# The experts' weights read in another order of rows, in a two-layer encoder step

## The chip, the cores and the metric

The kernel runs on one core of one Trainium2 chip. All data is float32. The metric is the device time of one execution in microseconds (us). The engines are named PE (TensorE, matrix products), PEld (its weight loads, which run beside the products), DVE (VectorE), ACT (ScalarE), POOL (GpSimd) and SP (SyncE, which issues most transfers). Sixteen DMA engines move data between the HBM and the on-chip memory SBUF, whose 128 partitions hold one row of a tile each.

## The reference, cut to what matters

Each of the two layers has a mixer and then a mixture of experts: 32 experts, of which every token takes two. The change touches the weights of these experts alone. One block of tokens `xb` of an expert `e` is computed so:

```python
D_MODEL, D_EXPERT, N_EXPERTS = 1024, 512, 32
# moe_w1, moe_w3: (DEPTH, N_EXPERTS, D_MODEL, D_EXPERT)
# moe_w2:         (DEPTH, N_EXPERTS, D_EXPERT, D_MODEL)
def expert_block(args):
    xb, e = args
    return (jax.nn.silu(xb @ w1[e]) * (xb @ w3[e])) @ w2[e]
```

The rows of `w1[e]` and `w3[e]` are summed over the 1024 elements of a token, and the rows of `w2[e]` over the 512 elements of the gated product. Both sums may be taken in any order of rows, as long as the other factor has the same order.

## The kernel before

The kernel is a row of phases, each with one program for every engine. `phase_experts` runs once per layer (its loop over e goes over the 32 experts) and is where the change is; a phase `phase_more` behind it takes experts with more than 128 tokens, and in this run its loop body is not entered.

**The plan of loads.** `make_plan` (line 289) lists every large weight of the whole program in the order in which it is used. SP works the list off in `load` (line 199), each entry into the next slot of a ring of six slots of 8 KB in each partition (`RING`, `UNIT`). Before an entry is issued, SP waits until the entry that held the slot has been used, which for the experts is the end of DVE's subtraction on it (`lo_ready`). So the ring is always six entries deep, and SP stands at that wait whenever a slot has not come free. SP runs ahead of the phase: the first six entries of a layer's experts are read during the phases before.

**An expert is six units of one megabyte.** `expert_units` gives their order: the two halves of `w1`, then the two halves of the expert before's `w2`, then the two halves of `w3`. An up unit (w1, w3) is half of a 1024x512 matrix, a down unit (w2) half of a 512x1024 matrix. Each is 2048 floats in each of the 128 partitions.

**Where the rows go.** For an up matrix, partition p holds rows 8p to 8p+7, and half `a` is rows 8p+4a to 8p+4a+3. In the HBM a half is 128 pieces of 8 KB, each followed by a gap of 8 KB (the other half). For a down matrix, half `a` puts rows 256a+p and 256a+128+p in partition p: two pieces of 4 KB, and all 256 pieces together are one megabyte without a gap.

**Precision by splitting.** A product in full precision is made of three: each weight unit is split by ACT into a rounded part (`wh`, line 2186) and by DVE into the rest (`wl`, line 2231), and likewise each token block (`xh`, `xl`, `gh`, `gl`). PE then takes high x high, low x high and high x low (`product`, line 236, whose matrix product is line 240). The buffers of split weights hold six units.

**The token block must have the same order of rows.** PE turns the gathered 128x1024 block of tokens into eight 128x128 pieces by eight transposes (line 2124): piece k has the columns k, k+8, k+16, ... (`x[:, e % 2, k:D:KT]`, a step of eight floats, 32 bytes), so that its row p belongs to matrix row 8p+k. The gated product is turned in four pieces of 128 neighbouring columns (line 2139, step of one float).

**PE's order in one expert:** the first half of w1, the four gate transposes of the expert before, the second half of w1, the 24 down products of the expert before, the eight token transposes of the next expert, and both halves of w3. That is 72 products 512 columns wide and 12 transposes. POOL gathers the next expert's tokens and scatters the results, on another DMA queue.

Of the kernel before, what the change touches and what calls it, by code (L numbers as in the profile page):

```python
# [14 lines left out]
P = 128  # L15
D = 1024
KT = D // P
# [14 lines left out]
DE = 512  # L32
# [17 lines left out]
K_ID, K_U, K_SU, K_ONE = 0, P, 2 * P, 3 * P  # L50
# [96 lines left out]
class Prog:  # L147


    def __init__(self, nc, ctx, io):  # L150
        self.nc, self.ctx, self.io = nc, ctx, io
        self.cst = ctx.enter_context(nc.sbuf_tensor("cst", [P, K_END], F32))
        self.ring = ctx.enter_context(nc.sbuf_tensor("ring", [P, RING * UNIT], F32))
        self.eps = ctx.enter_context(nc.sbuf_tensor("eps", [P, 1], F32))
        self.silu = ctx.enter_context(nc.sbuf_tensor("silu_c", [P, KT, 32], F32))
        self.arrived = [ctx.enter_context(nc.semaphore(f"arrived{j}")) for j in range(RING)]
        self.free_when = {}
        self.chains = {e: ctx.enter_context(nc.semaphore(f"chain_{e}")) for e in ("act", "dve", "pool")}
        self.chained = {e: 0 for e in self.chains}
        self.n_load = 0  # L160
        self.phase_sems = []
        self.place(make_plan(io))
# [72 lines left out]
def product(nc, out, terms, first=True, last=True):  # L235


    for n, (lh, ll, rh, rl) in enumerate(terms):
        for m, (a, b) in enumerate(((lh, rh), (ll, rh), (lh, rl))):
            ins = nc.tensor.matmul(out, a, b, start=first and n + m == 0, stop=last and n == len(terms) - 1 and m == 2)  # L240
    return ins
# [37 lines left out]
def kview(w, a, b):  # L279
    return w[:, a:b].rearrange("(p k) n -> p k n", k=KT)  # L280


def expert_units():

    steps = [[(e, 0)] * (e < NE) + [(e - 1, 2)] * (e > 0) + [(e, 1)] * (e < NE) for e in range(NE + 1)]
    return [(e, k, a) for step in steps for e, k in step for a in range(2)]


def make_plan(g):
    plan = []  # L290
    ada = lambda m: (kview(g["ada_w"][m // 6 // 2, m // 6 % 2], 512 * (m % 6), 512 * (m % 6) + 512), (P, KT, 512))
    plan += [ada(m) for m in range(MOD_FIRST)]
    w = g["ab_w_in"][0]
    cols = [(0, 512), None, (C_QKV, C_QKV + 512), (C_QKV + 512, C_QKV + 1024), (C_QKV + 1024, C_GA),
            (C_GV, C_LR), (C_GR, C_QKV), (C_GG, C_GG + 512)]
    for i, ab in enumerate(cols):
        if ab:
            plan.append((kview(w, *ab), (P, KT, ab[1] - ab[0])))
        else:
            plan.append(([kview(w, C_LR, C_GR), kview(w, C_GA, C_GG)], (P, KT, GLR + 2 * NH)))  # L300
        plan += [ada(m) for m in mod_after(i)]
    plan += [ada(m) for m in range(MOD_LATE, 24)]
    wo = g["ab_w_out"][0].rearrange("(k p) n -> p k n", p=P)
    plan += [(wo[:, :, 512 * j:512 * j + 512], (P, KT, 512)) for j in range(2)]

    def moe(l):
        for e, k, a in expert_units():
            if k < 2:
                w = (g["moe_w1"], g["moe_w3"])[k][l, e]
                plan.append((kview(w, 0, DE)[:, 4 * a:4 * a + 4, :], (P, KT // 2, DE)))  # L310
            else:
                plan.append((g["moe_w2"][l, e].rearrange("(j p) n -> p j n", p=P)[:, 2 * a:2 * a + 2, :], (P, 2, D)))
    moe(0)
    w = g["mla_w_in"][0]
    plan += [(kview(w, 0, QR), (P, KT, QR)), (kview(w, QR, QR + KVR + ROPE), (P, KT, KVR + ROPE))]
    w = g["mla_w_uq"][0].rearrange("(k p) n -> p k n", p=P)
    plan += [(w[:, :, 768 * j:768 * j + 768], (P, QR // P, 768)) for j in range(2)]
    plan.append((g["mla_w_ukv"][0].rearrange("(k p) n -> p k n", p=P), (P, KVR // P, 2048)))
    wo = g["mla_w_out"][0].rearrange("(k p) n -> p k n", p=P)
    plan += [(wo[:, :, 512 * j:512 * j + 512], (P, KT, 512)) for j in range(2)]  # L320
    moe(1)
    return plan

# [19 lines left out]
def mod_after(i):  # L343

    m = MOD_FIRST + sum(MOD_AFTER[0:i])
    return range(m, m + MOD_AFTER[i])
# [1711 lines left out]
def phase_experts(g, l, rt):  # L2058
# [4 lines left out]
    nc, io = g.nc, g.io  # L2063
# [4 lines left out]
    with ExitStack() as ctx:  # L2068
# [3 lines left out]
        x, y = sb("x", [P, 2, D]), sb("y", [P, 2, D])  # L2072
        xh, xl = sb("xh", [P, 2, KT, P], F32R), sb("xl", [P, 2, KT, P], F32R)
        wh, wl = sb("wh", [P, BUFS, UNIT], F32R), sb("wl", [P, BUFS, UNIT], F32R)
        s, gm = sb("s", [P, DE]), sb("gm", [P, DE])
        gh, gl = sb("gh", [P, DE // P, P], F32R), sb("gl", [P, DE // P, P], F32R)
        px, p1, p3, pg, py = ps("px", [P, KT, P]), ps("p1", [P, DE]), ps("p3", [P, DE]), ps("pg", [P, DE // P, P]), ps("py", [P, 2, 512])
# [9 lines left out]
        with nc.Block() as block:  # L2087
            @block.sync
            def _(sp):
                g.stream(sp, base + len(order))  # L2090
# [26 lines left out]
            @block.tensor  # L2117
            def _(pe):
                def take_rows(e):
                    pe.wait_ge(x_here[e % 2], 16 * (e // 2 + 1))  # L2120
                    if e:
                        pe.wait_ge(xl_ready, e)
                    for k in range(KT):
                        last = nc.tensor.transpose(px[:, k, :], x[:, e % 2, k:D:KT], g.c(K_ID, P))  # L2124
                    last.then_inc(tx_done, 1)

                def up(out, e, k, a):
                    u = index[e, k, a]
                    pe.wait_ge(lo_ready, u + 1)
                    h, lo = part(wh, u), part(wl, u)  # L2130
                    product(nc, out, [(xh[:, e % 2, 4 * a + q, :], xl[:, e % 2, 4 * a + q, :], h[:, q, :], lo[:, q, :])
                                      for q in range(4)], a == 0, a == 1).then_inc(unit_done, 1)

                def gate_transposes(e):
                    pe.wait_ge(gm_ready, e + 1)
                    if e:
                        pe.wait_ge(gl_ready, e)
                    for q in range(DE // P):
                        last = nc.tensor.transpose(pg[:, q, :], gm[:, q * P:(q + 1) * P], g.c(K_ID, P))  # L2139
                    last.then_inc(tg_done, 1)  # L2140

                def down(e):
                    pe.wait_ge(gl_ready, e + 1)
                    if e:
                        pe.wait_ge(y_ready, e)
                    for a in range(2):
                        u = index[e, 2, a]
                        pe.wait_ge(lo_ready, u + 1)
                        h, lo = part(wh, u), part(wl, u)
                        for c in range(2):  # L2150
                            cols = slice(512 * c, 512 * c + 512)
                            last = product(nc, py[:, c, :], [(gh[:, 2 * a + q, :], gl[:, 2 * a + q, :], h[:, q, cols], lo[:, q, cols])
                                                             for q in range(2)], a == 0, a == 1)
                        last.then_inc(unit_done, 1)

                take_rows(0)
                for e in range(NE + 1):
                    if e < NE:
                        pe.wait_ge(xl_ready, e + 1)
                        if e:  # L2160
                            pe.wait_ge(s_ready, e)
                        up(p1[:], e, 0, 0)
                    if e:
                        gate_transposes(e - 1)
                    if e < NE:
                        up(p1[:], e, 0, 1)
                    if e:
                        down(e - 1)
                    if e + 1 < NE:
                        take_rows(e + 1)  # L2170
                    if e < NE:
                        if e:
                            pe.wait_ge(gm_ready, e)
                        up(p3[:], e, 1, 0)
                        up(p3[:], e, 1, 1)
# [791 lines left out]
```

## Time and profile before

| | |
|---|---|
| time, median of 3 runs | 2395.77 us (2395.77 to 2396.71) |
| span of the profiled execution, first to last instruction | 2393.5 us |
| mean granted clock of PE | 0.908 of full |
| PE busy | 1992.2 us (83%) |
| DVE busy | 1591.7 us (67%) |
| ACT busy | 1287.2 us (54%) |
| moved by DMA | 560.52 MB, of which 384 loads of 1024 KB are the experts' |

The profiled execution is one of its own, and its own time is the span in the table, 2.3 us below the median of the timed runs. In the page's picture of 40 slices of 59.8 us, the two stretches in which every engine's digit is high and the DMA moves 360 to 385 GB/s are the two expert stages, about 690 to 1260 us and 1750 to 2320 us. Together they are nearly half the time. "L2186" is line 2186 of the kernel; "idle before" is time in which an engine stood still ahead of an instruction, and the name behind the arrow is what ended it. A name such as `ex_wh` is a tile of `phase_experts`, and `ring<-in_moe_w` a load of an expert's weights.

### The profile page before, as it was taken

What the parts mean: (1) busy time and instruction counts of PE and PEld (TensorE: products, weight loads), DVE (VectorE), ACT (ScalarE), POOL (GpSimd) and SP (SyncE); (2) the same over time, 40 slices, a digit from 0 to 9 for tenths busy, and PEclk for the clock granted to TensorE, in tenths of its full rate; (3) what the DMA queues carried; (4) which work ended last, traced back from release to release, by engine and by line L of the source; (5) the groups of instructions that cost most, each with busy time, mean ns of one, the idle gap of its engine ahead of it and who ended that gap; (6) DMA issues with size and microseconds to landing.
All of it is one profiled execution on the core that took longest, in us unless ns stands there. A gap on an engine that the chain in (4) does not pass through costs nothing. (4 is left out here: it accounts for less than half of the span.)

```text
span 2393.5 us, 33476 instructions
## 1 busy us (share of the span) xinstructions
PE 1992.2 (83%) x13496; PEld 1649.8 (69%) x13496; DVE 1591.7 (67%) x1745; ACT 1287.2 (54%) x1417; POOL 213.3 (9%) x278
## 2 busy tenths in 40 slices
PE   3699976775859999999992778898679999999990
PEld 2699846775848888888881535557568888888870
DVE  3164156557568888888984325764568888888874
ACT  2146422223337777777771533442257777877763
POOL 0121101200011111111100000000011111111100
PEclk7899998997869999999996798999779999999995
DMA  9454203265248999999995140005169999999965
GB/s 335 144 178 142 102 15 124 101 221 177 110 162 322 367 372 375 375 385 368 364 350 208 55 173 1 1 1 173 75 225 374 368 367 366 367 367 368 373 241 178
DMA packets 160283, 560.52 MB, mean 234 GB/s; under 512 B 34189, under 2 KB 40362, under 8 KB 126978
## 3 DMA queue, kind: packets, MB, share of 16 engines
q1 hardware_dynamic: 139714, 538.14, 61.0%
q0 software_dynamic: 20416, 20.22, 2.4%
q8 instruction: 110, 1.80, 0.3%
q14 instruction: 43, 0.35, 0.0%
HBM read 556.84 MB, written 50.70 MB: 254 GB/s over the span
## 5 line engine op out<-in xcount | busy, mean ns | idle before, releaser
L2231 DVE TENSOR_TENSOR ex_wl<-ring,ex_wh 128x2048 fp32r<-128x2048 f32 x384 | 867.7, 2288 | 113.9 <-ACT ex_wh L2186 113.9
L2186 ACT CAST ex_wh<-ring 128x2048 fp32r<-128x2048 f32 x384 | 712.5, 1909 | 0.0
L240 PE MATMUL ex_p<-ex_wh,ex_xh 128*128 128x512 f32 x1024 | 414.9, 405 | 8.3 <-DVE ex_xl L2236 8.3
L240 PE MATMUL ex_p<-ex_wl,ex_xh 128*128 128x512 f32 x1024 | 402.8, 393 | 0.0
L240 PE MATMUL ex_p<-ex_wh,ex_xl 128*128 128x512 f32 x1024 | 402.2, 393 | 0.0
L240 PEld LDWEIGHTS ex_p<-ex_wh,ex_xh 128*128 128x128 f32 x1024 | 194.7, 190 | 46.1 <-DVE ex_xl L2236 9.9
L240 PEld LDWEIGHTS ex_p<-ex_wl,ex_xh 128*128 128x128 f32 x1024 | 194.3, 190 | 42.9
L240 PEld LDWEIGHTS ex_p<-ex_wh,ex_xl 128*128 128x128 f32 x1024 | 194.9, 190 | 36.9
L240 PE MATMUL ex_py<-ex_wh,ex_gh 128*128 128x512 f32 x512 | 199.4, 389 | 2.8 <-DVE ex_gl L2252 2.8
L240 PE MATMUL ex_py<-ex_wl,ex_gh 128*128 128x512 f32 x512 | 199.7, 390 | 0.0
L240 PE MATMUL ex_py<-ex_wh,ex_gl 128*128 128x512 f32 x512 | 199.2, 389 | 0.0
L2100 POOL DMA_INDIRECT yrow<-ex_y,put x64 | 64.5, 1008 | 1026.2 <-ACT ex_y L2221 1010.4
L2199 ACT CAST ex_gh<-ex_pg 128x512 fp32r<-128x512 f32 x64 | 37.6, 588 | 154.4 <-PE ex_pg L2139 154.4
L2221 ACT COPY ex_y<-ex_py 128x1024 f32<-128x1024 f32 x64 | 65.0, 1016 | 90.8 <-PE ex_py L240 90.8
L240 PEld LDWEIGHTS ex_py<-ex_wh,ex_gh 128*128 128x128 f32 x512 | 96.3, 188 | 23.3 <-DVE ex_gl L2252 3.3
L240 PEld LDWEIGHTS ex_py<-ex_wl,ex_gh 128*128 128x128 f32 x512 | 96.1, 188 | 20.0
L240 PEld LDWEIGHTS ex_py<-ex_wh,ex_gl 128*128 128x128 f32 x512 | 96.1, 188 | 20.0
L2236 DVE TENSOR_TENSOR ex_xl<-ex_px,ex_xh 128x1024 fp32r<-128x1024 f32 x64 | 78.4, 1225 | 33.5 <-ACT ex_xh L2193 33.5
L240 PE MATMUL ab_z<-ab_hh,ab_wh 128*128 128x288 f32 (+3 forms) x272 | 80.1, 294 | 4.4 <-DVE ab_wl L272 4.4
L2124 PEld LDWEIGHTS ex_px<-cst,ex_x 128*128 128x128 f32 x512 | 67.7, 190 | 22.2 <-DMA ex_x<-hrow,take 17.2
L2124 PE MATMUL ex_px<-cst,ex_x 128*128 128x128 f32 x512 | 68.7, 278 | 16.9 <-DMA ex_x<-hrow,take 16.9
L240 PE MATMUL ab_z<-ab_hh,ab_wl 128*128 128x288 f32 (+3 forms) x272 | 79.5, 292 | 0.0
(451 smaller groups left out, 3537.7 us busy)
## 6 DMA issues: line engine op xcount, KB each, us to landing
ring<-in_moe_w SPq DMA_DIRECT2D x384, 1024.0 KB, 7.2
ring<-in_ada_w SPq DMA_DIRECT2D x24, 2048.0 KB, 9.6
ring<-in_ab_w_in SPq DMA_DIRECT2D x7, 2048.0 KB, 9.1
cb_y<-yrow SPq DMA_DIRECT2D x16, 512.0 KB, 9.7
xres<-x SPq DMA_DIRECT2D x12, 512.0 KB, 2.6
x<-xres SPq DMA_DIRECT2D x12, 512.0 KB, 9.5
ring<-in_ab_w_out SPq DMA_DIRECT2D x2, 2048.0 KB, 10.8
ring<-in_mla_w_out SPq DMA_DIRECT2D x2, 2048.0 KB, 13.8
```

The costliest lines, as they stand in the source:

```text
L240: ins = nc.tensor.matmul(out, a, b, start=first and n + m == 0, stop=last and n == len(terms) - 1 and m == 2)
L2100: pool.indirect_dma_start(out=io["yrow"], out_offset=bass.IndirectOffsetOnAxis(ap=rt.put[:, e:e + 1], axis=0), in_=y[:, e % 2, :], in_offs ...
L2124: last = nc.tensor.transpose(px[:, k, :], x[:, e % 2, k:D:KT], g.c(K_ID, P))
L2186: nc.scalar.copy(part(wh, u), g.view(base + u)).then_inc(hi_ready, 1)
L2199: nc.scalar.copy(gh[:], pg[:]).then_inc(gh_ready, 1)
L2221: nc.scalar.copy(y[:, (e - 1) % 2, :].rearrange("p (a n) -> p a n", a=2), py[:]).then_inc(y_ready, 1)
L2231: nc.vector.tensor_tensor(part(wl, u), g.view(base + u), part(wh, u).bitcast(F32), ALU.subtract).then_inc(lo_ready, 1)
L2236: nc.vector.tensor_tensor(xl[:, e % 2], px[:], xh[:, e % 2].bitcast(F32), ALU.subtract).then_inc(xl_ready, 1)
```

## The change

It touches three places. In the plan, a half of an up matrix is now rows 512a to 512a+511, and partition p holds the four rows 512a+4p to 512a+4p+3: 8 KB in each partition, and the next partition's piece follows at once, so that the half is one megabyte without a gap. A half of a down matrix has the same 256 rows as before, but partition p now holds the neighbours 256a+2p and 256a+2p+1: 128 pieces of 8 KB in place of 256 of 4 KB. To fit, token piece k now takes every fourth column (step 16 bytes) of one half of the block, and gate piece q every second column (step 8 bytes) of one half of the product. No instruction is added, taken away or moved: on every engine the same operations stand in the same order with the same shapes, except that the 128 loads of down halves have one run per partition in place of two.

```diff
+def up_rows(k):
+
+    at = D // 2 * (k // 4) + k % 4
+    return slice(at, D // 2 * (k // 4 + 1), KT // 2)
+
+
+def down_rows(q):
+
+    at = DE // 2 * (q // 2) + q % 2
+    return slice(at, DE // 2 * (q // 2 + 1), 2)
...
         for e, k, a in expert_units():
             if k < 2:
                 w = (g["moe_w1"], g["moe_w3"])[k][l, e]
-                plan.append((kview(w, 0, DE)[:, 4 * a:4 * a + 4, :], (P, KT // 2, DE)))
+                rows = w[D // 2 * a:D // 2 * (a + 1), :]
+                plan.append((rows.rearrange("(p k) n -> p k n", k=KT // 2), (P, KT // 2, DE)))
             else:
-                plan.append((g["moe_w2"][l, e].rearrange("(j p) n -> p j n", p=P)[:, 2 * a:2 * a + 2, :], (P, 2, D)))
+                rows = g["moe_w2"][l, e][DE // 2 * a:DE // 2 * (a + 1), :]
+                plan.append((rows.rearrange("(p j) n -> p j n", j=2), (P, 2, D)))
...
                     for k in range(KT):
-                        last = nc.tensor.transpose(px[:, k, :], x[:, e % 2, k:D:KT], g.c(K_ID, P))
+                        last = nc.tensor.transpose(px[:, k, :], x[:, e % 2, up_rows(k)], g.c(K_ID, P))
...
                     for q in range(DE // P):
-                        last = nc.tensor.transpose(pg[:, q, :], gm[:, q * P:(q + 1) * P], g.c(K_ID, P))
+                        last = nc.tensor.transpose(pg[:, q, :], gm[:, down_rows(q)], g.c(K_ID, P))
```

`phase_more` keeps its own order of rows.

## Rows read from the trace of the kernel before

**Rows 1.** The page's slices over the whole span, 59.8 us each.
```profile
PE   3699976775859999999992778898679999999990
...
GB/s 335 144 178 142 102 15 124 101 221 177 110 162 322 367 372 375 375 385 368 364 350 208 55 173 1 1 1 173 75 225 374 368 367 366 367 367 368 373 241 178
```
**Rows 2.** Busy time by stretch: the middle of the first expert stage.
```profile
core 0: us, PE busy (x) PEld busy (x) DVE busy (x) ACT busy (x) POOL busy (x), PEclk, DMA share, GB/s
...
800.00:1200.00 400.00, 400.00 (x1888) 330.48 (x1887) 357.81 (x204) 312.04 (x225) 44.55 (x44) 1.00 0.99 372
```
**Rows 3.** Waits of SP's queue in 800 to 1200 us: total, times, longest.
```profile
SPq L210 <- DVE ex_wl L2231: 352.0, 135, 4.2
```
**Rows 4.** Waits of ACT, the same stretch.
```profile
ACT ex_gh L2199 <- PE ex_pg L2139: 52.2, 23, 2.3
ACT ex_y L2221 <- PE ex_py L240: 27.6, 22, 1.3
ACT ex_s L2215 <- PE ex_p L240: 8.2, 23, 0.4
```
**Rows 5.** ACT's weight casts, whole span: count, busy us, mean ns, idle before.
```profile
L2186 ACT CAST ex_wh<-ring 128x2048 fp32r<-128x2048 f32 x384 | 712.5, 1909 | 0.0
```
**Rows 6.** Timeline of ACT over one expert: start us, us, instruction.
```profile
901.24 1.01 ACT L2221 COPY ex_y<-ex_py 128x1024 f32<-128x1024 f32 x1 [1.25 <-PE ex_py L240]
...
903.05 5.52 ACT L2186 CAST ex_wh<-ring 128x2048 fp32r<-128x2048 f32 x3
...
911.33 1.92 ACT L2186 CAST ex_wh<-ring 128x2048 fp32r<-128x2048 f32 x1
...
919.05 1.02 ACT L2221 COPY ex_y<-ex_py 128x1024 f32<-128x1024 f32 x1 [1.25 <-PE ex_py L240]
```
**Rows 7.** Timeline of DVE, same expert.
```profile
905.00 4.49 DVE L2231 TENSOR_TENSOR ex_wl<-ring,ex_wh 128x2048 fp32r<-128x2048 f32 x2 [0.58 <-ACT ex_wh L2186]
...
910.01 2.29 DVE L2231 TENSOR_TENSOR ex_wl<-ring,ex_wh 128x2048 fp32r<-128x2048 f32 x1
```
**Rows 8.** The ring's loads in 800 to 1200 us.
```profile
DMA to landing us min/median/max: 5.9/7.2/9.8
```
**Rows 9.** DMA in stretches with a backlog: 1297 to 1307 us, and issues of 1391 to 1411 us.
```profile
1297.00:1307.00 10.00, 0.00 (x0) 0.00 (x0) 8.91 (x8) 2.91 (x3) 0.00 (x0) 0.50 1.03 414
...
GB/s 0 0 43 123 117 190 418 399 430 424 510 426 393 475 393 442 393 442 475 393 303 401 385 393 389 385 393 393 389 393 369 381 385 389 389 393 385 393 389 393
...
ring<-in_mla_w_ukv SPq DMA_DIRECT2D x1, 2048.0 KB, 10.1
```
**Rows 10.** Timeline of PE: transposes at full clock, step 1, 8 and 1.
```profile
568.41 1.03 PE L1851 MATMUL out_tp<-cst,ab_o 128*128 128x128 f32 x8
...
901.04 1.04 PE L2124 MATMUL ex_px<-cst,ex_x 128*128 128x128 f32 x8
...
910.15 0.66 PE L2139 MATMUL ex_pg<-cst,ex_gm 128*128 128x128 f32 x4
```
**Rows 11.** Transposes by line: ns of one, min/median/max.
```profile
L2124 PEld LDWEIGHTS ex_px<-cst,ex_x x512: 185/189/231, 686.8 to 2301.3; 128*128 128x128 f32 x171
...
L2139 PEld LDWEIGHTS ex_pg<-cst,ex_gm x256: 137/140/143, 712.7 to 2325.1; 128*128 128x128 f32 x128
```
**Rows 12.** PE's wait for a transfer in 660 to 760 us.
```profile
PE ex_px L2124 <- DMA ex_x<-hrow,take: 8.0, 1, 8.0
```
**Rows 13.** A stretch without weight traffic, and product starts there and with traffic.
```profile
717.00:723.00 6.00, 6.00 (x26) 4.88 (x26) 2.87 (x2) 4.20 (x3) 0.00 (x0) 0.97 0.03 12
...
720.28 0.39 PE L240 MATMUL ex_py<-ex_wh,ex_gh 128*128 128x512 f32 x1
720.50 0.39 PE L240 MATMUL ex_py<-ex_wh,ex_gl 128*128 128x512 f32 x1
...
914.99 0.39 PE L240 MATMUL ex_py<-ex_wh,ex_gl 128*128 128x512 f32 x1
915.22 0.39 PE L240 MATMUL ex_py<-ex_wl,ex_gh 128*128 128x512 f32 x1
```

## The prediction, made before the changed kernel was run

> **What bounds the kernel now.** I read the page's slices first, for where the time is. The 13th to 21st and the 31st to 39th slice are the two expert stages: PE is at 9 in every one, and the traffic is 360 to 385 GB/s in most [rows 1]. No other part of the program reads an expert's weights except for six loads ahead of each stage, so the change lives there.
>
> The busy times of 400 us out of the first stage come next. PE is busy 400.00 of 400.00 us at a granted clock of 1.00, the DMA engines are at a share of 0.99 and 372 GB/s, DVE is at 89% and ACT at 78% [rows 2]. Two resources look full, and the reader has to see which of them is waited for. A share of 0.99 says that an engine nearly always had a packet in work; it does not say that somebody was short of data.
>
> The waits settle it. SP, which issues the loads, stands 352.0 of the 400 us at "slot free" (135 loads, 2.6 us each) [rows 3]: the ring is refilled at the pace at which DVE frees it. ACT is the first reader of a weight unit. All its waits in the stretch are for PE (52.2 + 27.6 + 8.2 = 88.0 us, which is what is left of 400 beside its 312 busy) and none is for a transfer [rows 2, 4]. Over the whole span its 384 weight casts have 0.0 us of idle time before them [rows 5]. PE's list of waits in the same 400 us is empty. So the stage is paced by PE: one expert takes 919.05 - 901.24 = 17.81 us [rows 6], and 64 of them are 1140 us.
>
> How far are the loads from mattering? The first cast of a group of three starts at 903.05 and each takes 5.52/3 = 1.84 us, so the third starts at 906.73 [rows 6]; DVE ends its subtraction on that unit at 910.01 + 2.29 = 912.30 [rows 7]. The slot's next load is issued then and its cast comes one expert after the old one, at 906.73 + 17.81 = 924.54: 12.2 us for the load. For the single cast at 911.33, subtracted at once, and for the first of the three (903.05, subtracted by 905.00 + 4.49/2 = 907.25) the same sum gives about 13.6. A load lands 7.2 us after its issue in the median and 9.8 at the worst [rows 8]. There are 5.0 us of slack in the median and 2.4 in the worst load.
>
> **The change part by part.**
>
> *Loads of up halves (256).* Same bytes, same 8 KB runs, other addresses. Whatever they gain is hidden: with 2.4 us of slack at the worst and no wait to remove, a faster load gives 0. If the addresses were bad, the cost is that of a rival below. The trace does have reads of consecutive rows under a backlog: 4 KB rows in 1297 to 1307 us ran at 414 GB/s, and the stretch with `w_ukv` (8 KB rows, each next to the last) at 393 to 475 [rows 9], both above the 372 that the stage asks for [rows 2]. I take 0.
>
> *Loads of down halves (128).* 8 KB runs in place of twice as many of 4 KB, the same megabyte. Hidden in the same way; 0.
>
> *SP.* 384 issues before and after, each behind a wait of 2.6 us on average; a shorter issue is time at that wait. 0.
>
> *Token transposes (512).* Eight per expert, on PE, the engine that sets the pace, so this must be priced. Their step falls from 32 to 16 bytes. The trace has both ends: eight transposes of neighbouring columns span 1.03 us and eight with a step of 32 bytes span 1.04 us [rows 10]. The load into PE's array does differ, 189 ns against 140 for neighbouring columns [rows 11], but it runs beside the product of the transpose before, and the spans show that it is covered. A step of 16 bytes lies between: bounds 0 and -64 x 0.01 = -0.6 us. The first load of a group is behind the last down product. I take 0.
>
> *Gate transposes (256).* Four per expert, from neighbouring columns to a step of 8 bytes. Three of the four loads are covered as above. The first is not: PE stands until DVE has written the gated product, then loads and begins. So the bounds are 0 (if 8 bytes load like neighbours, 140 ns) and 64 x (189 - 140) = 3.1 us (if they load like 32 bytes) [rows 11]. The value nearer to the rows is the neighbours' (8 bytes are nearer to 4 than to 32): 0, with 3.1 kept for the range.
>
> The Trainium skill, page "SBUF — State Buffer", section "Door 1: The DMA port swizzle", says that SBUF is read in lines of 16 bytes and that a reader needs at least two hits in a line to run at full rate. By it the step of 8 bytes (two hits) is free, the step of 32 is not, and 16 (one hit) stays as slow as 32; the 189 against 140 ns of [rows 11] agree for 4 and 32 bytes, and no row shows 8 or 16. The sum would be 0 by it. Its remark that fp32 may be "strided for free" up to 4 would make the token loads 140 ns; since they are covered, the sum would be 0 as well.
>
> *Contention inside the core.* Products start 0.22 us apart in 717 to 723 us, when the DMA share is 0.03, and 0.23 apart at 914.99, with traffic at full flow [rows 13]. Weight traffic does not slow PE in a way that another pattern could give back. 0.
>
> *Starts of the stages.* PE's only wait for a transfer is for the first gather of tokens, 8.0 us [rows 12]; no expert weight is in flight ahead of it, since the six early ones had their slots filled long before. 0.
>
> The sum is 0, between -0.6 and +3.1 us, made against the profiled span of 2393.5 us. The timed median lies 2.3 us above that span, and the difference carries over: 2395.8 us.
>
> **The rivals.**
>
> *A. Gapless reads are slower, and the loads become the bound (slower).* All sixteen engines would work in one megabyte instead of two, and if they meet in the same part of the HBM the rate falls. It decides when the rate falls under the 372 GB/s that the pace needs, or when landing takes more than 12.2 us. At 360 GB/s an expert would take 372 x 17.81 / 360 = 18.40 us, 0.59 more, +38 us over 64; at 350 it is +1.12 us each, +72 us. For it: the share is 0.99 already [rows 2], so there may be little room. Against it: the consecutive rows of [rows 9] ran above 390. The Trainium skill, page "DMA: Bandwidth & Descriptors", section "Latency and other measured facts", has large power-of-two distances between rows as the slow case and laying out contiguously as the cure; no run here shows it, and it speaks against A.
>
> *B. The loads were in the way after all (faster).* If a 0.99 share meant that landing times stretched into PE's path, shorter landings would give something. Downs in 8 KB pieces and gapless ups would take perhaps 0.5 us off a landing. The price needs a wait: the 88.0 us of ACT's are all for PE [rows 4]. What could be left is in the starts, some 10 us per stage in which PE, DVE and ACT wait on one another; half of that in both stages would be -10 us. Nothing in the rows speaks for it.
>
> *C. Token loads set PE's pace where I took them as covered (faster).* With 49 ns off each of 512 transposes, -25 us. Against it are the 1.03 and 1.04 us of [rows 10].
>
> *D. The gate loads cost their 3.1 us (slower, within what counts as no change).* Half of it would be 1.6 us.
>
> *E. The change doesn't do what it says.* The pieces may be cut into the same packets as before. It would give 0 as well, and only the packet counts would tell it from the forecast.
>
> **How the numbers follow.** A measurement of this kernel can tell about 0.2%, 4.8 us, from no change. The forecast of no change, D and E in it: 0.86. A: 0.07. B: 0.04. C: 0.02. The last 0.01 is a slower case that I don't name. Within 0.2%: 0.86; faster: 0.06; slower: 0.08. The likeliest case's own range is 2395.2 to 2398.9 us, widened to 2392 to 2400 for the spread of single runs (0.9 us in three) and for the clock, which falls at each start of a stage and can shift by a microsecond or two. These 8 us hold the 0.86 nearly whole, so the range need not reach into A or B.
>
> **What would show it.** Right: the stretch 800 to 1200 us still has PE at 400 of 400; an expert still takes 17.8 us; ACT's weight casts still have 0.0 us idle before them; loads of 1024 KB land in 7 us or less; the count of packets is 128 x 128 = 16384 lower and the loss is in the 4 KB ones; SP waits as long or longer for DVE. Token loads read 189 ns if a step of 16 bytes is slow, 140 if it isn't; gate loads 140 ns, and the eight transposes still span 1.04 us. Wrong: an idle entry of ACT's casts behind `ring<-in_moe_w`, a landing above 12 us, a period other than 17.8, or gate loads of 189 ns with a longer idle time of ACT before `ex_gh`.

## The result, and the profile after

The changed kernel is slower: 2405.19 us median against 2397.18 (10 runs each), a ratio of 1.0039 with a 95% interval of 1.0025 to 1.0053, that is 6 to 13 us. That is small, but the interval excludes no change. The forecast was 2395.8 us and no change. The time lies outside the range of 2392 to 2400.

The profiled execution of the changed kernel, from its page (span and busy times; then, further down, the traffic, and ACT's weight casts, which answer to [rows 5]):

```profile
span 2408.0 us, 33476 instructions
...
PE 2002.5 (83%) x13496; PEld 1660.1 (69%) x13496; DVE 1592.4 (66%) x1745; ACT 1289.1 (54%) x1417; POOL 213.3 (9%) x278
...
DMA packets 143899, 560.52 MB, mean 233 GB/s; under 512 B 34189, under 2 KB 40362, under 8 KB 94210
...
L2200 ACT CAST ex_wh<-ring 128x2048 fp32r<-128x2048 f32 x384 | 711.9, 1904 | 0.0
```

The same bytes go in 143899 packets; before it was 160283. The difference is 16384 = 128 x 128, the second piece of each partition in 128 down halves, as the change says. The casts still never wait for a load. Busy time by stretch over the 400 us of [rows 2]:

```profile
800.00:1200.00 400.00, 400.00 (x1873) 331.81 (x1873) 354.44 (x201) 311.83 (x225) 44.55 (x44) 1.00 0.98 370
```

The loads of the ring in this stretch, as [rows 8] (min, median, max), and SP's wait for a free slot, as [rows 3], have not moved either:

```profile
DMA to landing us min/median/max: 6.0/7.2/9.8
```

```profile
SPq L210 <- DVE ex_wl L2245: 354.8, 134, 4.3
```

PE is busy all the time at full clock, as before, but gets through less: 1873 matrix instructions in place of 1888. Where they go is in PE's timeline (start, duration, instruction), which answers to [rows 10]:

```profile
897.96 1.11 PE L2138 MATMUL ex_px<-cst,ex_x 128*128 128x128 f32 x8
...
906.90 0.39 PE L240 MATMUL ex_p<-ex_wl,ex_xh 128*128 128x512 f32 x1
907.12 0.73 PE L2153 MATMUL ex_pg<-cst,ex_gm 128*128 128x128 f32 x4
907.61 0.47 PE L240 MATMUL ex_p<-ex_wh,ex_xh 128*128 128x512 f32 x1
...
915.90 1.11 PE L2138 MATMUL ex_px<-cst,ex_x 128*128 128x128 f32 x8
```

One expert now takes 915.90 - 897.96 = 17.94 us in place of 17.81. Over the 62 steady experts that is 8.1 us, against the 8.0 of the medians. Both kinds of transposes are longer: eight of the tokens span 1.11 us where they had 1.04, four of the gate 0.73 where they had 0.66. The loads into the array, by line (ns, min/median/max), answer to [rows 11]:

```profile
L2138 PEld LDWEIGHTS ex_px<-cst,ex_x x512: 195/209/227, 683.4 to 2314.1; 128*128 128x128 f32 x171
...
L2153 PEld LDWEIGHTS ex_pg<-cst,ex_gm x256: 193/209/231, 708.2 to 2338.1; 128*128 128x128 f32 x128
```

Both read 209 ns. That is longer than the 140 of neighbouring columns and also longer than the 189 of the old step of 32 bytes. Steps of 8 and of 16 bytes do not lie between the two rows by which I had bounded them.

### The profile page after: what moved, and what is told of

The parts are those of the page before. It is cut to its first block and busy times, and to the rows that moved or that the text cites. A ratio compares the mean times of both kernels' runs of the same rounds, so it can differ in the third digit from the quotient of the medians.

```text
span 2408.0 us, 33476 instructions
## 1 busy us (share of the span) xinstructions
PE 2002.5 (83%) x13496; PEld 1660.1 (69%) x13496; DVE 1592.4 (66%) x1745; ACT 1289.1 (54%) x1417; POOL 213.3 (9%) x278
## 2 busy tenths in 40 slices
DMA packets 143899, 560.52 MB, mean 233 GB/s; under 512 B 34189, under 2 KB 40362, under 8 KB 94210
```

## The experiments

Ten kernels. Theory T: the transposes cost the time, by their steps, and the loads from the HBM do nothing. Rival L: the gapless loads disturb PE or the ring. The verdicts rest on two things: the time against before, and the period, the distance between two starts of token transposes in PE's timeline. Each ratio is against executions of the kernel before that were timed beside the run. e5, e6 and e7 were timed once each, so for them only the traces count.

**e1, the new addresses with the old transposes.** Against the changed kernel:

```diff
-                        last = nc.tensor.transpose(px[:, k, :], x[:, e % 2, up_rows(k)], g.c(K_ID, P))
+                        last = nc.tensor.transpose(px[:, k, :], x[:, e % 2, k:D:KT], g.c(K_ID, P))
...
-                        last = nc.tensor.transpose(pg[:, q, :], gm[:, down_rows(q)], g.c(K_ID, P))
+                        last = nc.tensor.transpose(pg[:, q, :], gm[:, q * P:(q + 1) * P], g.c(K_ID, P))
```

> The new addresses of all 384 loads, the transposes as before; so the token block and the weight rows stand in different orders and the experts' part of the output is another one. Theory T (the steps of the transposes cost PE its pace, the loads cost nothing): period of one expert 17.80 us, load into the array 189 and 140 ns, time within 0.2% of before. Theory L (the gapless loads disturb PE or the ring): period 17.94 us, +8 to +9 us.

Measured: ratio 0.9985 (0.9972 to 0.9999). PE's timeline of e1:

```profile
897.10 1.04 PE L2138 MATMUL ex_px<-cst,ex_x 128*128 128x128 f32 x8
906.21 0.66 PE L2153 MATMUL ex_pg<-cst,ex_gm 128*128 128x128 f32 x4
914.89 1.04 PE L2138 MATMUL ex_px<-cst,ex_x 128*128 128x128 f32 x8
```

A period of 17.79 us: the 384 gapless loads alone leave the pace as it was. L falls.

**e2, the new transposes with the old addresses.** The opposite half: `make_plan` as before, the two transposes as changed.

> The new steps of the transposes (16 bytes for the tokens, 8 bytes for the gate), the loads as before; the experts' part of the output is another one. T: period 17.94 us, array loads 209 ns, +8 to +9 us (+0.35%). L: period 17.80 us, array loads of 189 to 209 ns that cost nothing, within 0.2%.

Measured: ratio 1.0034 (1.0021 to 1.0047), period 17.94 us. PE's timeline of e2:

```profile
902.56 1.11 PE L2136 MATMUL ex_px<-cst,ex_x 128*128 128x128 f32 x8
911.72 0.73 PE L2151 MATMUL ex_pg<-cst,ex_gm 128*128 128x128 f32 x4
920.50 1.11 PE L2136 MATMUL ex_px<-cst,ex_x 128*128 128x128 f32 x8
```

The whole loss is there with the loads as they were. T holds, on both sides.

**e3 and e4, the change of one kind of half alone.** e3 has the down halves' plan with `down_rows`, e4 the up halves' plan with `up_rows`; both compute the full result.

> Only the down halves changed, loads and gate transposes (step 8 bytes) together. T: four gate transposes span 0.73 us in place of 0.66, the period is 0.04 to 0.07 us longer than 17.80, +3 to +4 us. L: if the 8 KB pieces of w2 are what disturbs, the whole +8 us.

> Only the up halves changed, loads and token transposes (step 16 bytes) together. T: eight token transposes span 1.11 us in place of 1.04, the period is 0.07 to 0.10 us longer, +4 to +6 us; e3 and e4 together give the 0.14 us of the whole change. L: +8 us if the gapless up halves are what disturbs.

Measured: e3 1.0015 (1.0004 to 1.0026), e4 1.0010 (1.0000 to 1.0020). PE's timeline of e3:

```profile
904.17 1.04 PE L2137 MATMUL ex_px<-cst,ex_x 128*128 128x128 f32 x8
913.28 0.75 PE L2152 MATMUL ex_pg<-cst,ex_gm 128*128 128x128 f32 x4
922.09 1.04 PE L2137 MATMUL ex_px<-cst,ex_x 128*128 128x128 f32 x8
```

and of e4:

```profile
911.49 1.11 PE L2137 MATMUL ex_px<-cst,ex_x 128*128 128x128 f32 x8
920.65 0.64 PE L2152 MATMUL ex_pg<-cst,ex_gm 128*128 128x128 f32 x4
929.33 1.11 PE L2137 MATMUL ex_px<-cst,ex_x 128*128 128x128 f32 x8
```

The periods are 17.92 and 17.84: +0.11 for the four gate transposes and +0.03 for the eight token transposes, 0.14 together. (As means of 54 experts of each trace they are 17.803 before, 17.941 in the changed kernel, 17.913 in e3 and 17.844 in e4, so the parts make 0.15 where the whole makes 0.14.) I had expected 0.04 to 0.07 and 0.07 to 0.10, so the sizes stood the wrong way round. The reason is the wait ahead of the gate. In e4 the token transposes are 0.07 us longer, but the first gate load waits less for DVE's gated product. Waits in 800 to 1200 us (total, times, longest), before and e4:

```profile
PEld ex_pg L2139 <- DVE ex_gm L2248: 6.8, 23, 0.3
```

```profile
PEld ex_pg L2152 <- DVE ex_gm L2261: 5.3, 22, 0.2
```

That is 0.30 us for each expert before and 0.24 in e4. From the last product to the first gate transpose PE needs 0.26 us before (909.89 to 910.15) and 0.23 in e4 (920.43 to 920.65), which is the distance of two products, and the four gate transposes then span 0.64 in place of 0.66. DVE ends the gated product 9.06 us after the start of the token transposes before and 9.09 in e4, so its chain keeps nearly its old pace. More than half of what the tokens lose is time that PE stood still anyway. e3 has no such cover; its wait is 6.8 us in 23 times, as before.

**e5, a mixture of steps.** The eight token transposes of an expert with steps of 8, 1, 2, 3, 4, 5, 6, 7 floats, one after the other, in the kernel before.

```diff
-                    for k in range(KT):
-                        last = nc.tensor.transpose(px[:, k, :], x[:, e % 2, k:D:KT], g.c(K_ID, P))
+                    nc.tensor.transpose(px[:, 0, :], x[:, e % 2, 0:1024:8], g.c(K_ID, P))
+                    nc.tensor.transpose(px[:, 1, :], x[:, e % 2, 0:128:1], g.c(K_ID, P))
...
+                    last = nc.tensor.transpose(px[:, 7, :], x[:, e % 2, 0:896:7], g.c(K_ID, P))
```

> Before, but the eight token transposes of an expert read with steps 8, 1, 2, 3, 4, 5, 6, 7 floats in this order, and the four gate transposes with 4, 4, 2, 1; so the experts' part of the output is another one. Each has a line of its own. If a step of 16 bytes or more is what makes an array load slow (the lines-of-16-bytes rule), steps 1, 2 and 3 read 140 ns and 4 to 8 the same value. If every step above one float is slow and the distance matters no further, 2 to 8 read 209 ns and only the old 8 was spared for another reason. If there are conflicts with the second operand, the values will be uneven: 189 for 8, 209 for 2 and 4, and for the odd steps something else.

The border at 16 bytes is refuted: a step of 2 read 196 ns. But each load runs beside a product whose own weights had another step, and the values 196, 203, 207, 208, 223, 227 for steps 2 to 7 rise with the place in the row, so they could not be told from an effect of place. This led to e6.

**e6, one step per expert.** All eight transposes of an expert with the same step, which changes from expert to expert.

> Before, but all eight token transposes of an expert read with one step, which goes 8, 1, 2, 3, 4, 5, 6, 7 floats over eight experts in turn (and the gate transposes 1, 2, 3, 4); the experts' part of the output is another one. It frees the sweep of the mixture of steps. Theory M (a load's own time grows with the step but is short of the product's 109 ns only for steps 1 and 8): array loads 140 ns for 1, 209 for 2 to 5, more for 6 and 7, 189 for 8; eight transposes span 1.04 us at 1 and 8, 1.11 at 2 to 5, 1.2 at 6 and 7. Theory B (16 bytes is a border): 1.03 or 1.04 us for 1 to 3, 1.11 for 4 and above; it already has the gate's step of 2 against it.

The loads of e6 by line, in the order of steps 8, 1, 2, 3, 4, 5, 6, 7 floats (ns, min/median/max):

```profile
L2125 PEld LDWEIGHTS ex_px<-cst,ex_x x64: 185/187/231, 682.8 to 2176.0; 128*128 128x128 f32 x64
...
L2128 PEld LDWEIGHTS ex_px<-cst,ex_x x64: 139/140/140, 694.0 to 2193.9; 128*128 128x128 f32 x64
...
L2131 PEld LDWEIGHTS ex_px<-cst,ex_x x64: 195/209/209, 716.0 to 2211.8; 128*128 128x128 f32 x64
...
L2134 PEld LDWEIGHTS ex_px<-cst,ex_x x64: 194/196/203, 733.9 to 2229.7; 128*128 128x128 f32 x64
...
L2137 PEld LDWEIGHTS ex_px<-cst,ex_x x64: 197/209/209, 751.8 to 2247.6; 128*128 128x128 f32 x64
...
L2140 PEld LDWEIGHTS ex_px<-cst,ex_x x64: 191/203/203, 769.7 to 2265.5; 128*128 128x128 f32 x64
...
L2143 PEld LDWEIGHTS ex_px<-cst,ex_x x64: 210/239/240, 787.5 to 2283.4; 128*128 128x128 f32 x64
...
L2146 PEld LDWEIGHTS ex_px<-cst,ex_x x64: 197/216/216, 805.6 to 2301.3; 128*128 128x128 f32 x64
```

Groups of eight transposes in PE's timeline of e6, steps 8, 1, 2, 3, 4, 5 and 6 (with step 7 the eight span 1.13 us):

```profile
823.75 1.04 PE L2125 MATMUL ex_px<-cst,ex_x 128*128 128x128 f32 x8
...
841.66 1.03 PE L2128 MATMUL ex_px<-cst,ex_x 128*128 128x128 f32 x8
...
859.48 1.11 PE L2131 MATMUL ex_px<-cst,ex_x 128*128 128x128 f32 x8
...
877.42 1.07 PE L2134 MATMUL ex_px<-cst,ex_x 128*128 128x128 f32 x8
...
895.28 1.11 PE L2137 MATMUL ex_px<-cst,ex_x 128*128 128x128 f32 x8
...
913.23 1.08 PE L2140 MATMUL ex_px<-cst,ex_x 128*128 128x128 f32 x8
...
931.05 1.23 PE L2143 MATMUL ex_px<-cst,ex_x 128*128 128x128 f32 x8
```

The reader is to see two things. The load's time is no rising function of the step: neighbours 140, then 209, 196, 209, 203, 239, 216, and the step of 8 falls back to 187. And the span of eight follows the load only above some 190 ns: 1.03 and 1.04 us at 140 and 187, 1.07 at 196, 1.08 at 203, 1.11 at 209, 1.13 at 216, 1.23 at 239. Up to the old step's 187 ns the load doesn't show in the pace; above it, the pace follows the load. Why the border lies there is not shown: the starts are 109 ns apart below it, which is shorter than any of these loads. Theory M had the right border, but took steps 2 to 5 as equal. The old kernel's step of 8 floats was the slowest load of these that is still covered.

**e7, the identity in another place.**

> As e6, but the identity that streams through the array while the next load runs lies in a tile of its own near the token block in place of the constants' tile. If the slow steps come from a clash between the load's reads and the identity's stream, which places share, the values of e6 move by more than 5 ns for some steps. If the step alone sets the load's time, all stay within 2 ns of e6.

Measured medians, steps 8 and 1 to 7: 187, 140, 209, 197, 211, 200, 239, 216 ns. Three steps move by 1 to 3 ns, none by 5. One of the three moves, 3 ns at step 5, is more than the 2 ns that I had allowed if the step alone counts, but no clash of some size with the identity's place shows. The place of the token block was not varied, and why 8 floats are quicker than 2 and 4 is not settled.

**e8, the gate transposes two products later.** This tests the other half of the loss, PE's uncovered wait, in the kernel before the change:

```diff
+                    if between:
+                        q0 = (xh[:, e % 2, 4 * a, :], xl[:, e % 2, 4 * a, :], h[:, 0, :], lo[:, 0, :])
+                        nc.tensor.matmul(out, q0[0], q0[2], start=False, stop=False)
+                        nc.tensor.matmul(out, q0[1], q0[2], start=False, stop=False)
+                        between()
+                        nc.tensor.matmul(out, q0[0], q0[3], start=False, stop=False)
...
-                    if e:
+                    if e == NE:
                         gate_transposes(e - 1)
                     if e < NE:
-                        up(p1[:], e, 0, 1)
+                        up(p1[:], e, 0, 1, (lambda: gate_transposes(e - 1)) if e else None)
```

> Before, with the four gate transposes moved two products later, into the second half of w1. The result is the same. The trace of before shows 0.26 us from the last product to the first gate transpose in place of 0.227, and 0.164 to the second in place of 0.109: PE waits for DVE's product and then for a load that nothing covers. If that is the exposed place which made the change slower, the period falls from 17.80 to 17.71 us, -5 to -6 us in all (ratio 0.9977). Rival: the gate's chain (ACT's rounding, DVE's rest, the down products) is late by the 0.45 us that it starts later, and the period stays or grows.

Measured: 2387.92 us, ratio 0.9965 (0.9953 to 0.9977). It is faster than both kernels. PE's timeline of e8, at the start of the first stage and in its middle:

```profile
695.03 1.04 PE L2124 MATMUL ex_px<-cst,ex_x 128*128 128x128 f32 x8
708.33 0.66 PE L2148 MATMUL ex_pg<-cst,ex_gm 128*128 128x128 f32 x4
716.58 1.04 PE L2124 MATMUL ex_px<-cst,ex_x 128*128 128x128 f32 x8
...
911.68 1.05 PE L2124 MATMUL ex_px<-cst,ex_x 128*128 128x128 f32 x8
921.22 0.60 PE L2148 MATMUL ex_pg<-cst,ex_gm 128*128 128x128 f32 x4
929.42 1.05 PE L2124 MATMUL ex_px<-cst,ex_x 128*128 128x128 f32 x8
```

The four transposes span 0.60 us in place of 0.66, so the first load is covered, and the period is 17.74: -0.06 or -0.07 for each of 62 experts, some -4 us. The rest is at the start of each stage. From the second to the third group of token transposes e8 needs 716.58 - 695.03 = 21.55 us. Before needed 23.62, and there the granted clock fell after PE had waited 1.94 us for the first gated product. Busy times by stretch, before first, then e8 in its first stage and, in the last row, its second (the columns are those of [rows 2]; the clock is the third value from the end):

```profile
712.00:716.00 4.00, 3.32 (x13) 2.71 (x14) 1.31 (x3) 0.59 (x1) 0.00 (x0) 0.74 1.04 399
716.00:718.00 2.00, 2.00 (x8) 1.57 (x7) 0.00 (x0) 0.29 (x1) 0.00 (x0) 0.66 0.42 176
```

```profile
705.00:708.40 3.40, 3.40 (x9) 2.14 (x9) 3.28 (x3) 0.00 (x0) 0.00 (x0) 0.52 0.98 367
...
708.00:712.00 4.00, 4.00 (x19) 3.13 (x19) 0.97 (x2) 1.26 (x3) 0.00 (x0) 0.96 0.99 368
712.00:718.00 6.00, 6.00 (x32) 5.09 (x32) 4.25 (x2) 4.74 (x4) 0.00 (x0) 1.00 0.35 100
...
1763.00:1777.00 14.00, 11.89 (x54) 9.60 (x55) 9.22 (x7) 5.97 (x5) 0.00 (x0) 1.00 0.68 266
```

The move doesn't simply keep the clock up. In e8's first stage the clock fell as well, to half of full (1.2 GHz) for 3.4 us, but earlier, in work that PE does ahead of the gated product, where it would else have waited. In e8's second stage the clock stayed at full. Both took 21.55 us, so what costs is a fall behind the wait. Of the 18 stage starts in the nine profiles without the move, 14 had it there and took 23.6 to 23.7 us. Four took 22.0: in the first stages of e1, e6 and e7 the clock fell ahead of the end of the wait, which shrank from some 2.0 us to 0.6 to 0.8, and in that of e4 it didn't fall. All six with the move took 21.3 to 21.7, two of them with an early fall and four with none. So a late fall costs 1.6 us, and filling the wait with two products gives some 0.4 us more. Why the fall comes early, late or not at all is not shown. In this pair of profiles two stages at 2.1 us and 4 us of period make 8 of the 8.4 us that the ratio gives. My expectation had the steady part a little too large and left the stage starts out.

**e9, the whole change with the same move.**

> The whole change, with the four gate transposes moved two products later as in e8. The result is the same. If the change costs through two places, slow loads that nothing covers (the first gate load and PE's wait ahead of it) and slow loads that outlast the product beside them (0.011 us each), the move covers the first and leaves the second: period 17.74 (e8) + 11 x 0.011 = 17.86 us, between e8 and the changed kernel, ratio to before about 1.000 to 1.001. If the first gate load is no part of it, the period is 17.94 less the same 0.06 as from before to e8, 17.88.

Measured: 0.9988 (0.9976 to 1.0000) and this timeline of PE:

```profile
898.10 1.11 PE L2138 MATMUL ex_px<-cst,ex_x 128*128 128x128 f32 x8
907.73 0.63 PE L2162 MATMUL ex_pg<-cst,ex_gm 128*128 128x128 f32 x4
915.96 1.11 PE L2138 MATMUL ex_px<-cst,ex_x 128*128 128x128 f32 x8
```

The period is 17.86 us, as expected. With the move the slow steps cost 17.86 - 17.74 = 0.12 us, which is about 11 transposes at 0.011. The first gate load is covered now: 0.63 against e8's 0.60 is three steps of 0.01. The time came out 0.2% better than the period alone says, because the stage starts gained here too (21.65 us in both stages).

**e10, three products later.**

> Before, with the gate transposes three products later instead of two. The result is the same. If the wait is already covered at two, the period is 17.74 us again and the time that of e8. If the third product makes the gate's chain late (ACT's rounding starts 0.23 us later and holds DVE's subtractions), the period is above 17.74. If two were one too few, it is 17.71.

Measured: 0.9958 (0.9942 to 0.9975), 2386.37 us, period 929.67 - 911.93 = 17.74. The same as e8 within the intervals: two products were enough, and the third makes nothing late. e8 and e10 are the two versions that beat both kernels, by 0.35% and 0.42% against before.

## Why the prediction was wrong, point by point

*What bounds the kernel.* Right. PE paces the stages, and no cast waits for a weight load, before or after. e1 shows the loads' share in the pace as zero.

*Loads of up and down halves, and SP: 0.* Right for the pace. e1's time is 0.15% below before, at the edge of its interval, with the period unchanged. In its profile the second interval between groups of token transposes in the first stage is 21.97 us in place of 23.62, and in the second stage it is not shorter; e4, e6 and e7 have the same short interval, so it is no mark of the gapless loads. I can't say what the 0.15% is; e2 without them and the changed kernel with them differ by nothing that the intervals show.

*Token transposes, bounds -0.6 and 0.* This is the first step that failed. I took a step of 16 bytes to lie between neighbours and 32 bytes, since both ends span 1.03 to 1.04 us. But the load's time is not ordered by the step (e6), and at 209 ns it is no longer covered. Each transpose takes 0.12 us in place of 0.11, eight of them 0.07 us. More than half of it falls into the wait for the gated product (e4: +0.03).

*Gate transposes, bounds 0 and +3.1.* The second step, the same fault with a larger price. The upper bound was 64 x 49 ns, one uncovered load at 189. In fact the load is 209 (69 ns more than 140, not 49), and the three that I took as covered set a slower pace too. The wait for DVE's product stood in none of my terms: PE's list of waits was empty, but that of its loads has the 6.8 us shown with e4. e3 measured +0.11 us per expert, 7 us by the period over 64; its timed ratio gives 3.6 us (1 to 6). By the starts in PE's timelines (means of 54 experts, changed kernel against before) the token group takes 0.067 us more, the gate group 0.075 more and the way to the first gate transpose 0.033 less, 0.11 together. The other 0.03 of the 0.14 us lies in the products just behind the two groups, 0.015 each.

*The rule of the Trainium skill, "SBUF — State Buffer", "Door 1: The DMA port swizzle".* It had two hits in a line of 16 bytes as free, and fp32 as free up to a step of 4. Here steps of 2 and 4 floats read 209 ns against 140, and 8 floats, which hit no line twice, 187. For this operation the rule doesn't hold, and the measurement decides. I had chosen 0 partly beside it, where no row showed 8 or 16 bytes: that was the warning.

*The rivals.* A fell (landing 7.2 us, 370 GB/s, e1), B too. The slices of [rows 9] that I gave as 393 to 475 in fact go from 303 to 510 GB/s while the backlog lasts, which bears on A but changes nothing here. C pointed at the right place with the wrong sign: the token loads do set PE's pace, from about 190 ns up, and the old kernel stood just below. D had the mechanism of the first gate load and too small a price. E is refuted by the packets. The chance of 0.08 for slower was too small because I had no row for the two new steps, and put both inside bounds taken from either side of them.

*What I named as signs.* A period other than 17.8 came, with 17.94. "Gate loads of 189 ns with a longer idle time of ACT before `ex_gh`" came too, at 209 ns and with ACT's wait up from [rows 4]:

```profile
ACT ex_gh L2213 <- PE ex_pg L2153: 54.2, 23, 2.4
```

## What to carry to other kernels

A load that hides beside other work is free only up to some length, here about 190 ns. Look how near the edge it is, and price a new operand pattern by what happens if it crosses over, once for each instruction. Two measured points bound a third only where the quantity is known to be ordered between them. And before transfers are made cheaper, ask whether anybody waits for them: here nobody did, while the wait in front of the gate transposes, once filled with two products, gave 0.35%, half of it in the steady experts and half at the starts of the two stages.

## What the runs showed of the hardware

Loads of a 128x128 float32 operand into PE's array ahead of a transpose took 140 ns for neighbouring columns and, for steps of 2 to 8 floats, 209, 196, 209, 203, 239, 216 and 187 ns, the same within 3 ns with the identity in another tile. At full clock, transposes in a row start 0.11 us apart up to a load of 187 ns, 0.12 apart at 209 and 0.14 at 239.

Gapless megabytes in 8 KB pieces and the old patterns landed in the same time (7.2 us). PE's wait of 1.94 us at the start of a stage was followed by a stretch at a granted clock of 0.66 to 0.74. With this fall behind the wait a stage start took 23.6 to 23.7 us (14 of 18). With the fall ahead of the wait's end (3) or without one (1) it took 22.0, so a late fall costs 1.6 us. With two or three products moved ahead of the transposes it took 21.3 to 21.7 in six of six, in two of them with the clock at about half (0.52 in e8) for 3.4 us ahead of the transposes.
